# Key tiles of 112 rows, a mask product from selector rows, scan products in column parts

**Trace summary.** The page is one execution under the profiler, slowest core; times in us unless marked ns, Lnnn a source line. Parts: engine busy times, 40 slices in busy tenths (PEclk is TensorE's granted clock), DMA queues, the critical chain, the costliest instruction groups (busy, mean ns, idle before and its releaser), DMA issues.

```text
span 508.4 us, 9751 instructions; the slowest of 8 cores (500.8 to 508.4 us)
## 1 busy us (share of the span) xinstructions
PE 474.9 (93%) x4052; PEld 285.5 (56%) x4052; DVE 264.5 (52%) x563; ACT 197.5 (39%) x428; POOL 32.5 (6%) x56
## 2 busy tenths in 40 slices
PE   0976999999999999999999999999999999999894
PEld 0444676334477878686868777444565533334462
DVE  2534451770388787887878786732112501445223
ACT  3523332542547373636464644325003401333121
POOL 1000001001021111010202020100000000000000
PEclk9988999999999999999999999999999999999899
DMA  8993989999993627272618170999999999999980
GB/s 231 321 320 102 304 295 308 295 339 338 306 300 150 208 83 228 81 230 72 240 40 272 53 259 0 297 327 324 345 338 313 338 320 335 337 304 344 340 290 30
DMA packets 22236, 126.54 MB, mean 249 GB/s; under 512 B 2912, under 2 KB 5600, under 8 KB 9264
## 3 DMA queue, kind: packets, MB, share of 16 engines
q1 hardware_dynamic: 20864, 122.14, 73.1%
q10 hardware_dynamic: 1328, 3.77, 2.5%
HBM read 124.18 MB, written 1.73 MB: 248 GB/s over the span
## 4 chain that ended last, share of the span: by engine, by line
PE 83%; DMA 8%; DVE 4%; ACT 3%; issue 1%; DVEq 0%; SPq 0%; ACTq 0%
PE psum L452 31%; PE psum L441 7%; PE psum L443 7%; PE psum L442 7%; DMA raw_w<-in_o 6%; PE psum L1560 3%; PE psum L495 3%; PE psum L1546 2%; DMA x_win<-in_x 2%; PE psum L507 2%; PE psum L428 1%; PE psum L416 1%; PE psum L1569 1%; PE psum L1579 1%; PE psum L430 1%
## 5 line engine op out<-in xcount | busy, mean ns | idle before, releaser
L441 PE MATMUL psum<-hp_hi,w_hi 128*128 128x512 f32 x168 | 66.9, 398 | 0.2 <-DVE w_lo L367 0.2
L443 PE MATMUL psum<-hp_hi,w_lo 128*128 128x512 f32 x168 | 65.6, 391 | 0.0
L442 PE MATMUL psum<-hp_lo,w_hi 128*128 128x512 f32 x168 | 65.4, 389 | 0.0
L452 PE MATMUL psum<-raw_w,own 128*32 128x512 f32 x504 | 55.9, 594 | 0.2 <-ACT part L654 0.2
L1095 DVE SCALAR_TENSOR_TENSOR cv<-raw_c,rest_c,cv 128x512 f32<-128x512 f32 x72 | 54.1, 752 | 2.6
L452 PE MATMUL psum<-raw_w,hn 128*32 128x512 f32 (+1 forms) x384 | 39.7, 567 | 0.0
L441 PEld LDWEIGHTS psum<-hp_hi,w_hi 128*128 128x128 f32 x168 | 31.5, 188 | 7.4 <-issue 1.0
L443 PEld LDWEIGHTS psum<-hp_hi,w_lo 128*128 128x128 f32 x168 | 31.5, 188 | 6.8
L442 PEld LDWEIGHTS psum<-hp_lo,w_hi 128*128 128x128 f32 x168 | 31.6, 188 | 5.9
L452 PEld LDWEIGHTS psum<-raw_w,own 128*32 128x32 f32 x504 | 15.6, 110 | 34.2 <-issue 33.5
L764 ACT ACTIVATE th<-cv 128x512 f32<-128x512 f32 x24 | 15.1, 631 | 42.2 <-DVE cv L1095 42.1
(11 more groups left out here) (280 smaller groups left out, 777.1 us busy)
## 6 DMA issues: line engine op xcount, KB each, us to landing
raw_w<-in_o SPq DMA_DIRECT2D x51, 1024.0 KB, 22.3
raw_w<-in_ada SPq DMA_DIRECT2D x16, 1024.0 KB, 7.3
raw_more<-in_o SPq DMA_DIRECT2D x16, 1024.0 KB, 25.8
raw_w<-in_pro SPq DMA_DIRECT2D x8, 1024.0 KB, 16.0
raw_w<-in_w SPq DMA_DIRECT2D x8, 1024.0 KB, 11.2
raw_w<-in_w SPq DMA_DIRECT2D x8, 512.0 KB, 9.6
raw_w<-in_o SPq DMA_DIRECT2D x4, 768.0 KB, 26.0
raw_more<-in_o SPq DMA_DIRECT2D x4, 768.0 KB, 27.1
```

The lines of the kernel that those rows point to most:

```text
L441: pe.matmul(bank(p), wh, hp_hi[:, k, 0:WIN], start=k == 0, stop=False)
L442: pe.matmul(bank(p), wh, hp_lo[:, k, 0:WIN], start=False, stop=False)
L443: mm = pe.matmul(bank(p), wl, hp_hi[:, k, 0:WIN], start=False, stop=k == KB - 1)
L452: mm = pe.matmul(psum[OQ * q:OQ * (q + 1), banks[r], 0:width], x[:, k, OQ * rows_of:OQ * (rows_of + 1)], raw[:, at + width * chunk:at + wi ...
```

**Starting point.**

| | before |
|---|---|
| time, median (lowest to highest) | 532.0 us (531.32 to 532.67) |
| profiled execution: its own time | 510.24 us |
| profiled execution: span of its slowest core | 508.4 us |
| spans of the eight cores | 500.8 to 508.4 us |
| mean granted TensorE clock of the cores | 0.988 to 0.995 |
| TensorE busy | 474.9 us (93%) |
| weight loads busy | 285.5 us (56%) |
| VectorE, ScalarE busy | 264.5 us (52%), 197.5 us (39%) |
| DMA | 126.54 MB, mean 249 GB/s |
| chain of waits, by engine | PE 83%, DMA 8%, DVE 4%, ACT 3% |

**Computes.**

```python
h   = rmsnorm(x) * (1 + scale1) + shift1
z, xbc, dt, q, k, v, gates = split(h @ w_in)
# scan, per group of 4 heads
y = einsum('blsgr,bsgrp->blgrp', cb[..., None] * decay, x)      # decayed product
y = y + einsum('blgn,bgrpn->blgrp', Cm, h0) * exp(acs)
# attention: a query sees its own chunk of 64 and the two before it
s  = where(valid, q @ k.T * HEAD_DIM ** -0.5, min)
pr = sink_softmax(s, sinks);  o = pr @ v
x = x + gate1 * rmsnorm((sig(g_A) * (y @ w_ssm_out) + sig(g_B) * (o @ w_att_out)) @ w_out)
x = x + gate2 * rmsnorm((silu(conv(g)) * u) @ w_ffn_out)
```

**Patch.** Keys are held in three tiles of 112 rows in place of 128, so the scores have 336 columns in place of 384. The identity in the mask product is replaced by a selector: the distinct rows of the mask (at most 64) stand in rows 0 to 63 and again in rows 64 to 127 of the mask tile, and 128 further columns of the tile pick the mask row of each query; each of the two products uses one half of the rows. The decayed scan product of each head is made in two column parts, for queries 64 to 127 and 32 to 63; rows 0 to 31 of its result are no longer written. The rotation of the keys, the copies, the key and value outputs and the host's tiles follow the new sizes.

```diff
-KT = 3
-KEY0 = COLS - KT * P
-KEYS = KT * P
+KT, KW = 3, 112
+KEYS = KT * KW
+KEY0 = COLS - KEYS
...
-        ident_r = sb("ident_r", [P, P], F32R)
-        unseen_r = sb("unseen_r", [P, KEYS], F32R)
+        unseen_r = sb("unseen_r", [P, KEYS + P], F32R)
...
             for n in range(KT):
-                c = slice(KEY0 + P * n, KEY0 + P * (n + 1))
-                xh, xl = hp_hi[:, t, c], hp_lo[:, t, c]
-                pe.matmul(psum[:, LO_BANKS[n], :], xh, wh, start=t == 0, stop=False)
-                pe.matmul(psum[:, LO_BANKS[n], :], xl, wh, start=False, stop=False)
-                mm = pe.matmul(psum[:, LO_BANKS[n], :], xh, wl, start=False, stop=t == KB - 1)
+                c = slice(KEY0 + KW * n, KEY0 + KW * (n + 1))
+                xh, xl, out = hp_hi[:, t, c], hp_lo[:, t, c], psum[0:KW, LO_BANKS[n], :]
+                pe.matmul(out, xh, wh, start=t == 0, stop=False)
+                pe.matmul(out, xl, wh, start=False, stop=False)
+                mm = pe.matmul(out, xh, wl, start=False, stop=t == KB - 1)
...
-                act.activation(ident_r[:], ident[:], ACT.Copy)
...
-                    act.activation(p_t[:].rearrange("p a (n t) -> p a n t", n=KT)[:, :, :, Q0:],
-                                   psum[:, 5:7, 0:KEYS].rearrange("p a (n t) -> p a n t", n=KT)[:, :, :, Q0:], ACT.Copy).then_inc(p_t_read, 1)
+                    act.activation(p_t[0:KW].rearrange("p a (n t) -> p a n t", n=KT)[:, :, :, Q0:],
+                                   psum[0:KW, 5:7, 0:KT * P].rearrange("p a (n t) -> p a n t", n=KT)[:, :, :, Q0:],
+                                   ACT.Copy).then_inc(p_t_read, 1)
...
                     for par in range(2):
-                        mm = pe.matmul(psum[:, 5 + par, 0:KEYS], ident_r[:], unseen_r[:], start=False, stop=True)
+                        r = slice(HD * par, HD * (par + 1))
+                        mm = pe.matmul(psum[:, 5 + par, 0:KEYS], unseen_r[r, KEYS:], unseen_r[r, 0:KEYS], start=False, stop=True)
...
                     for r in range(HPG):
-                        mm = pe.matmul(psum[:, 4, GC + HD * r:GC + HD * (r + 1)], dec[:, r, :], x_dt[:, HD * r:HD * (r + 1)],
-                                       start=True, stop=True)
+                        for c in (slice(2 * OQ, P), slice(OQ, 2 * OQ)):
+                            mm = pe.matmul(psum[c, 4, GC + HD * r:GC + HD * (r + 1)], dec[:, r, c], x_dt[:, HD * r:HD * (r + 1)],
+                                           start=True, stop=True)
...
-                            mm = pe.transpose(psum[:, 5 + par, P * n:P * (n + 1)], pr[:, par, P * n:P * (n + 1)], ident[:])
+                            mm = pe.transpose(psum[0:KW, 5 + par, P * n:P * (n + 1)], pr[:, par, KW * n:KW * (n + 1)], ident[:])
...
-                            mm = pe.matmul(psum[HD * par:HD * (par + 1), 7, P:P + QT], k_sb[:, n, KV * HD + HD * kv:KV * HD + HD * (kv + 1)],
-                                           p_t[:, par, P * n + Q0:P * (n + 1)], start=n == 0, stop=n == KT - 1)
+                            mm = pe.matmul(psum[HD * par:HD * (par + 1), 7, P:P + QT], k_sb[0:KW, n, KV * HD + HD * kv:KV * HD + HD * (kv + 1)],
+                                           p_t[0:KW, par, P * n + Q0:P * (n + 1)], start=n == 0, stop=n == KT - 1)
...
+        rows_of, row_no = np.unique(seen, axis=0, return_inverse=True)
+        assert len(rows_of) <= HD
+        key_mask = np.zeros((P, KEYS + P), f32)
+        for first_row in (0, HD):
+            key_mask[first_row:first_row + len(rows_of), 0:KEYS] = np.where(rows_of, f32(0.0), f32(-1e30))
+            key_mask[first_row + row_no.reshape(-1), KEYS + np.arange(P)] = 1
```

More of the change, by code:

```diff
@@ L52 @@
 assert QT >= OWN + FTAPS - 1
+assert KEY0 <= WIN - QT - (CH - 1) - SPAN
 SCTX = WIN - S - (TAPS - 1)
@@ L235, in build @@
         pr = sb("pr", [P, 2, KEYS], F32, g_st)
-        p_t = sb("p_t", [P, 2, KEYS], F32, g_st)
-        key_mask, dt_rows = pr[:, 0, :], dec[:].rearrange("p h t -> p (h t)")
+        p_t = sb("p_t", [P, 2, KT * P], F32, g_st)
+        key_mask, dt_rows = pr[:].rearrange("p a k -> p (a k)")[:, 0:KEYS + P], dec[:].rearrange("p h t -> p (h t)")
         z_rest_th = b_tok
@@ L550, in _ @@
                             sp.wait_ge(k_ready, 1)
+                            at = KEY0 + 2 * KW - (WIN - SPAN)
                             for dst, c in (("k_out", 0), ("v_out", 256)):
-                                sp.dma_start(o[dst][0:64], k_sb[64:128, 1, c:c + 256]).then_inc(kv_out, 16)
-                                sp.dma_start(o[dst][64:128], k_sb[0:64, 2, c:c + 256]).then_inc(kv_out, 16)
+                                sp.dma_start(o[dst][0:at], k_sb[KW - at:KW, 1, c:c + 256]).then_inc(kv_out, 16)
+                                sp.dma_start(o[dst][at:], k_sb[0:SPAN - at, 2, c:c + 256]).then_inc(kv_out, 16)
                         if n == 3 and g >= 1:
@@ L721, in _ @@
                 for n in range(KT):
-                    act.activation(k_sb[:, n, :], psum[:, LO_BANKS[n], :], ACT.Copy).then_inc(kv_read, 1)
+                    act.activation(k_sb[0:KW, n, :], psum[0:KW, LO_BANKS[n], :], ACT.Copy).then_inc(kv_read, 1)
                 act.wait_ge(dt_done, 1)
@@ L726, in _ @@
                 act.activation(dt_rows, psum[:, 3, :], ACT.Copy).then_inc(dt_read, 1)
-                for dst, name in ((kv_ctx[:], "kv_ctx"), (key_mask, "key_mask")):
+                for dst, name in ((kv_ctx[0:KW], "kv_ctx"), (key_mask, "key_mask")):
                     act.dma_start(dst, i[name]).then_inc(in_early, 16)
@@ L1073, in _, with rotate @@
                 dve.wait_ge(halved, 2)
-                def rotate(buf, n, cos, sin, shape):
+                def rotate(buf, rows_of, n, cos, sin, shape):
                     x1, x2 = buf[..., 0:ROT], buf[..., ROT:2 * ROT]
@@ L1079, in rotate @@
                     for a, (x_, f_) in enumerate(((x1, cos), (x2, sin), (x2, cos), (x1, sin))):
-                        t = rt[:, a, 0:n * ROT].rearrange(shape[0], **shape[1])
+                        t = rt[0:rows_of, a, 0:n * ROT].rearrange(shape[0], **shape[1])
                         link(dve, dve.tensor_tensor(t, x_, f_, ALU.mult))
@@ L1130, in _ @@
                     dve.wait_ge(kv_read, n + 1)
-                    at = [rot[:, n, ROT * j:ROT * (j + 1)].unsqueeze(1).to_broadcast((P, KV, ROT)) for j in range(2)]
-                    rotate(k_sb[:, n, 0:KV * HD].rearrange("p (h d) -> p h d", d=HD), KV, at[0], at[1],
+                    at = [rot[0:KW, n, ROT * j:ROT * (j + 1)].unsqueeze(1).to_broadcast((KW, KV, ROT)) for j in range(2)]
+                    rotate(k_sb[0:KW, n, 0:KV * HD].rearrange("p (h d) -> p h d", d=HD), KW, KV, at[0], at[1],
                            ("p (h d) -> p h d", dict(d=ROT)))
                 dve.wait_ge(in_early, 16 * 2)
-                dve.tensor_tensor(k_sb[:, 1:KT, :], k_sb[:, 1:KT, :], kv_ctx[:], ALU.add).then_inc(k_ready, 1)
+                dve.tensor_tensor(k_sb[0:KW, 1:KT, :], k_sb[0:KW, 1:KT, :], kv_ctx[0:KW], ALU.add).then_inc(k_ready, 1)
                 dve.wait_ge(own_used, QC_O + KB)
@@ L1141, in _ @@
                 at = [rot[:, KT, ROT * j:ROT * (j + 1)].unsqueeze(1).to_broadcast((P, QH, ROT)) for j in range(2)]
-                rotate(q_sb[:].rearrange("p (h d) -> p h d", d=HD), QH, at[0], at[1], ("p (h d) -> p h d", dict(d=ROT)))
+                rotate(q_sb[:].rearrange("p (h d) -> p h d", d=HD), P, QH, at[0], at[1], ("p (h d) -> p h d", dict(d=ROT)))
                 dve.tensor_copy(rt[:, 0, 0:1], q_sb[:, 0:1]).then_inc(q_ready, 1)
@@ L1497, in turn_keys @@
                         for n in range(KT):
-                            mm = pe.transpose(psum[:, 3 + j, P * n:P * (n + 1)], k_sb[:, n, P * j:P * (j + 1)], ident[:])
+                            mm = pe.transpose(psum[:, 3 + j, KW * n:KW * (n + 1)], k_sb[0:KW, n, P * j:P * (j + 1)], ident[0:KW, 0:KW])
                         mm.then_inc(k_turned, 1)
@@ L1866, in core @@
         turns = np.concatenate([np.cos(ang), np.sin(ang)], 1).astype(f32)
-        tiles = np.stack([turns[s:s + P] for s in [KEY0 + P * m for m in range(KT)] + [OWN0]], 1)
+        turns = np.concatenate([turns, np.zeros((P, 2 * ROT), f32)])
+        tiles = np.stack([turns[s:s + P] for s in [KEY0 + KW * m for m in range(KT)] + [OWN0]], 1)
         q_tok, k_tok = tok[OWN0:WIN, None], tok[None, KEY0:]
@@ L1873, in core @@
             seen = (back >= 0) & (back <= SPAN // CH) & (k_tok >= 0)
-        kv_ctx = np.zeros((KT * P, 512), a["cache_k"].dtype)
+        kv_ctx = np.zeros((KEYS, 512), a["cache_k"].dtype)
+        rows_of, row_no = np.unique(seen, axis=0, return_inverse=True)
[4 more added lines that the diff above has]
+            key_mask[first_row + row_no.reshape(-1), KEYS + np.arange(P)] = 1
         state = np.zeros((GROUPS, NS, GC), a["state_ssm"].dtype)
@@ L1885, in core @@
             col_mask=np.broadcast_to((tok >= 0).astype(f32) * (tok < len(x)), (P, COLS)),
```

(2 more changed lines are left out.)

**Forecast.** TensorE was taken to bound the groups; savings of 0.11 (scores), 0.24 (mask), 0.10 (scan) and 0.07 us (turned probabilities) made 0.52 us a group, 4.2 us in all, giving 528 us, range 524 to 533.

**Outcome.** New time over old: 1.0128, so slower.

| | before | after |
|---|---|---|
| time, median (lowest to highest) | 531.61 us (508.48 to 568.25, 10 runs) | 534.51 us (513.78 to 561.74, 11 runs) |
| ratio after / before | | 1.0128, 95% interval 1.0081 to 1.0174 |
| span of core 7 in the profiled execution | 502.7 us | 509.6 us |

The kernel became slower by 1.3%; the interval lies wholly above 1. In most runs of both kernels some cores were granted a lower TensorE clock; the ratio, and every time compared from here on, takes only runs in which none was (508.48 and 508.74 us before, 513.78 to 516.51 us after), and the lines of after are read on core 7, whose clock was 0.994, as on core 7 of before.

The account below looks back on a forecast made before the run.

Parts of the forecast that it names:

- TensorE bounds the group loop: In the groups, at least 39.6 us of each 40 is TensorE work, so time saved in its queue shortens the run equally.
- The scan products in sixteen passes: In each group, passes of 64 and 32 weight columns at 47 ns take 0.75 us for 0.83, saving 0.10.
- The prediction's way to the other side: In the groups, small scan passes cost 104 ns each, adding 0.83 us a group, and mask halves do not overlap; about 537 us.
- The scores and the mask: In each group, 336 score columns for 384 save 0.11 us; mask products side by side on row halves save 0.24.
- The turned probabilities: In each group, they take 0.76 us, and 112 weight columns save 0.07.
- its scan term: In each group, the 0.10 us saving forecast for the scan products in column parts.
- the sum: Over TensorE's queue in a group, savings on scores, mask, scan products and turned probabilities: 0.52 us, times eight 4.2 us.

**Why the prediction was wrong.**

The kernel was slower by 1.3% (interval 0.8 to 1.7%) because each head's scan product alternates between weight tiles of 64 and of 32 columns, and TensorE loses time at each change of width: 0.15 us pass from the start of the last pass to the next weight load, where a pass of the same width follows after 0.06. The scan products took 1.95 us a group for 0.83. Put on the kernel before by themselves, the column parts made the stretch of the groups (from the first score product to the last value product) 10.0 us longer, 206.4 for 196.4 us, and the one run took 517.83 us for 506.7; with them undone and the rest of the change kept, the kernel took 0.9944 of the time before. What the load waits for at a change of width, no row names; that it waits for the passes in flight is the reading given here.

Point by point:

- TensorE bounds the group loop, and time in its queue reaches the end one for one. Right: before and after it is busy for at least 39.6 us of each 40 there, and the stretch of the groups, 7.8 us longer, stands against 6.5 us measured (4.1 to 8.8).
- The scan products in sixteen passes would take 0.75 us, at the pace of 47 ns that the value products have, and save 0.10 us a group. This step failed: they took 1.95 us, 1.12 more than before, and added 0.12 us more in their neighbours. The value products alternate between two places too, but all their weight tiles are 64 columns wide. With two parts of 64 in place of 64 and 32, sixteen passes took 0.62 us; with the widths in alternation they took 1.95. The pace was taken from a neighbour without its condition.
- The prediction's way to the other side was a fixed cost of 104 ns for each scan pass and mask halves that do not overlap, 537 us. The direction and nearly the size (5 us more; measured 6.5) came out, but by another mechanism: a pass has no fixed cost of 104 ns, as the same passes sorted by width took 1.17 us, with 56 to 58 ns from one to the next, and the mask halves do overlap, as both together take 0.57 us and each lasts that long. The range ended at 533, short of this case.
- The scores and the mask would save 0.35 us a group. They save 0.39, and then give 0.12 back in the product behind. That the 0.39 is near the 0.35 is luck, as neither part was sized rightly. From the scores to the mask it is 0.42 us, where 0.74 was forecast and 0.85 measured before, and from the mask to the next weight product 0.50, where 0.22 was forecast and 0.46 measured before. The mask product now has the 64 rows of the score products and follows them at once, and the change back to 128 rows comes at the next weight product; that this is why the time moved from one to the other is a reading of the rows, which no run isolated.
- The turned probabilities would save 0.07 us. With the scan products at full width they took 0.75 us for 0.76, so this was nothing: 112 weight columns were no cheaper here than 128. Without its scan term the sum forecast a gain of 0.42 us a group; the groups gave 0.28 (2.2 us in eight).

The Trainium skill says in "TensorEngine Tiling (Array Packing)", section "Key Properties", that changing the tiling mode, not merely the tile, drains TensorE, and its section "Available Configurations" lists 128 by 64 and 128 by 32 as different configurations. The traces agree in what they can show: a change of tile at one width cost nothing that can be seen (sixteen passes of 64 columns at two places in 0.62 us), and each change of width put 0.15 us between the last pass and the next load.

**What to carry to other kernels.**

When a product is cut into column or row parts, count the changes of tile shape along TensorE's queue, not only the passes: keep all parts of a run at one width, even where a wider part computes rows that nobody reads (64 and 64 took 0.62 us a group, 64 and 32 took 1.95), and, where two shapes are needed, sort by shape (1.17 us). A pace read from neighbouring rows holds only for the same sequence of shapes. Giving a small product the tile shape of the one ahead of it may pay too, as with the mask product, which followed the scores after 0.42 us for 0.85, but no run here isolated it. And where a loop's queue on the limiting engine is the same on every core, its length from the first to the last of its products settles what single runs leave open.

**What the runs showed of the hardware.**

- A change of the weight tile's width from 64 to 32 columns put 0.15 us between the start of the last pass and the next weight load, and as much from 32 to 64; the second pass behind the change came 0.08 us after the first for 32 columns and about 0.1 us for 64. Without a change, one pass of the same width at the same place followed another after 56 to 58 ns, whether 32 or 64 columns wide.
- Parts at two places and of one width ran side by side: sixteen passes of 64 weight columns in 0.62 us, against 1.17 us when the places did not alternate and one change of width stood between them.
- Coming from a full-width product into a 64-column part cost too: the product ahead of the scan products held the queue for 0.63 us where it held it for 0.54 before.
